# Cumulative decays of an SSD scan through DRAM and a broadcast DMA, in place of a broadcast product on TensorE

## What was changed

The ring goes from four slots to three, and the arena grows by 4096 columns: eight buffers `decay_in`, in which difference, clamp, exponential and product are all done in place. `pe_decay_sums` also makes the cumulative sums with heads on partitions (16 more products of 128 columns), VectorE copies them out, two DMAs write them to a DRAM scratch, and from there each step's four rows are read by one DMA that broadcasts them over the 128 partitions. `spread` is gone, `within` is issued in its own step, and the `gates` projection is issued ahead of the decay sums. SyncE issues the broadcasts after the load of `attkv`, and the loads of `z` and later ones after the last broadcast.

```diff
--- before.py
+++ after.py
@@ -85,10 +85,11 @@
 
 COLS = {"norm1": (0, 8), "norm2": (8, 8), "conv_w": (16, 60), "conv_b": (76, 12), "gate_b": (88, 24)}
 NCOLS = 112
-RING = 4
+RING = 3
 SLOT_W = 512
 EARLY = 8
 NSTREAM = 2
+NDECAY = 8
 
 
 FIRST_MODS = 4
@@ -176,7 +177,7 @@
     "pool_step": "branches_final",
     "pe_step": "modT_full cum_full lg_full logit_full rank_full",
     "act_step": "sp2 ecs_ready gsp ar_ready bme_ready gsq branch_rs sink_exp logit_exp all_stored",
-    "dve_step": "modc_ready neg_ready sp1 da_ready cum_ready wd_pre w_ready gabs ass_ready g_ready btm_ready sp_ready "
+    "dve_step": "modc_ready neg_ready sp1 da_ready cumt_ready cum_ready wd_pre w_ready gabs ass_ready g_ready btm_ready sp_ready "
                 "gss_ready sink_pre merged assigned route_ready last_ready",
 }
 
@@ -192,11 +193,13 @@
                "pool_x": 3 * TT, "wx_ready": 6, "upd_full": 6, "s_ready": 6, "inter_full": 6, "inter_done": 6, "yt_full": 4 * TT}
 FIRST_LAYER.update({sem: len(names.split()) for sem, names in STEPS.items()})
 FIRST_LAYER.update({n: 2 * first for n, first in NORMS.items()})
+FIRST_LAYER.update({f"decay_in{i}": 16 * 8 * TT // NDECAY for i in range(NDECAY)})
+FIRST_LAYER.update({"cum_saved": 32})
 for _names, _n in (
         ("cb_full cbm_ready y_evac b_full b_done kdt_full "
          "kdt_ready kv_full kv_done eb_ready qkd_ready sc_full gy_full gy_done qk_full qk_turned att_prep o_raw o_done", TT),
         ("p_ready yz_ready yt_act yt_dve rows_full row_ready", 2 * TT),
-        ("bc_full diff_done dm_ready e_ready m_ready ymm_done s_full nmax_ready p_exp pt_full pt_ready o_full", 8 * TT)):
+        ("diff_done dm_ready e_ready m_ready ymm_done s_full nmax_ready p_exp pt_full pt_ready o_full", 8 * TT)):
     FIRST_LAYER.update(dict.fromkeys(_names.split(), _n))
 
 
@@ -232,12 +235,13 @@
         tok_id = sb("tok_id", [P, TT], U32)
         zero_idx = sb("zero_idx", [P, NE + XTRA + 1], U32)
         extra = sb("extra", [P, 16], I32)
-        arena = sb("arena", [P, 22528])
+        arena = sb("arena", [P, 26624])
         ps = ctx.enter_context(nc.psum_tensor("ps", [P, 8, 512], F32))
 
 
         x_dram = nc.dram_tensor("x_scratch", (TOK, D), F32).ap()
         mod_dram = nc.dram_tensor("mod_scratch", (NL, 2, NMOD * D), F32).ap()
+        cum_dram = nc.dram_tensor("cum_scratch", (NL, TT, 32, P), F32).ap()
         h_dram = nc.dram_tensor("h_scratch", (TOK, D), F32).ap()
         tok_dram = nc.dram_tensor("tok_scratch", ((NE + XTRA + 1) * CAP, 1), U32).ap()
         y_dram = nc.dram_tensor("y_scratch", (SLOTS, D), F32).ap()
@@ -292,8 +296,9 @@
         xw = [[region(TMP + i * 2048 + d * 1024, 1024) for d in range(2)] for i in range(2)]
         state = region(TMP + 2048, 2, 1024)
         cbm = region(TMP + 4096, 2, 2, P)
-        dd = [region(12288, 512), region(12800, 512), region(TMP + 4608, 512)]
-        mm = [region(13312 + i * 512, 512) for i in range(2)]
+        dd = [region(12288, 512), region(12800, 512)]
+        decay_in = [region(22528 + i * 512, 512) for i in range(NDECAY)]
+        cum_rows = region(13312, 512)
         o = [0]
 
         def sm(*shape):
@@ -445,8 +450,6 @@
         def n_inters(l):
             return sum(b in tiles_of(l) for d in range(2) for b in ORDER[d][1:])
 
-        SPREAD = (3, 4, 7)
-
         def fills(l, step):
 
             groups_ = [("v", t) for t in range(TT)] + [("attq", t) for t in tiles_of(l)]
@@ -488,6 +491,28 @@
                 src, w = block_source(load["owner"], load["block"])
                 dst = ring[:, load["slot"], 0:src.shape[1], 0:w]
                 sp.dma_start(dst, src).then_inc(landed[load["slot"]], 16)
+
+        def sp_decays(sp, l):
+
+            sp.wait_ge(s("cumt_ready", l), count("cumt_ready", l, 1))
+            for d in range(2):
+                sp.dma_start(cum_dram[l, :, d * 16:(d + 1) * 16, :].rearrange("t h s -> h t s"),
+                             view(cum_rows[32 * d:32 * d + 16, :], TT, P)).then_inc(s("cum_saved", l), 16)
+            sp.wait_ge(s("cum_saved", l), count("cum_saved", l, 32))
+            for q, t in enumerate(tiles_of(l)):
+                for k in range(8):
+                    kq = q * 8 + k
+                    if kq >= NDECAY:
+
+                        sp.wait_ge(s("ymm_done", l), count("ymm_done", l, kq - NDECAY + 1))
+                    row = cum_dram[l, t, 4 * k:4 * k + 4, :].rearrange("h s -> (h s)").unsqueeze(0)
+                    sp.dma_start(decay_in[kq % NDECAY], row.to_broadcast([P, 512]))\
+                        .then_inc(s(f"decay_in{kq % NDECAY}", l), 16)
+
+        def loads_through(l, block):
+
+            own_loads = [load for load in loads if load["layer"] == l]
+            return [load["block"][0] for load in own_loads].index(block) + 1
 
         EXPERT = [("w1", 0), ("w3", 0), ("w1", 1), ("w3", 1), ("w2", 0), ("w2", 1)]
 
@@ -831,24 +856,15 @@
             for t in range(TT):
                 pe.matmul(ps[:, 4, t * 64:t * 64 + 16], upper, da[:, t, 0:16], start=True, stop=True)
                 pe.matmul(ps[:, 4, t * 64 + 16:t * 64 + 32], lower, da[:, t, 16:32], start=True, stop=True)
-                ins = pe.matmul(ps[:, 4, t * 64 + 32:t * 64 + 64], ones, da[:, t, :], start=True, stop=True)
+                pe.matmul(ps[:, 4, t * 64 + 32:t * 64 + 64], ones, da[:, t, :], start=True, stop=True)
+                for d in range(2):
+                    ins = pe.matmul(ps[32 * d:32 * d + 16, 5, t * P:(t + 1) * P], da[:, t, d * 16:(d + 1) * 16], tri[d],
+                                    start=True, stop=True)
             ins.then_inc(s("cum_full", l), 1)
 
         def pe_scan(pe, l):
             tiles = tiles_of(l)
             pe.wait_ge(s("ct_done", l), count("ct_done", l, 10))
-
-            def spread(q, t, k):
-                kq = q * 8 + k
-                if kq >= 3:
-
-                    pe.wait_ge(s("diff_done", l), count("diff_done", l, kq - 2))
-                d, quad = k // 4, k % 4
-                for i in range(4):
-                    h = d * 16 + quad * 4 + i
-                    ins = pe.matmul(ps[:, SPREAD[kq % 3], i * P:(i + 1) * P],
-                                    da[:, t, h:h + 1].to_broadcast([P, P]), tri[d], start=True, stop=True)
-                ins.then_inc(s("bc_full", l), 1)
 
             def within(q, t, k):
                 kq = q * 8 + k
@@ -861,11 +877,10 @@
                 for i in range(4):
                     h = quad * 4 + i
                     ins = pe.matmul(ps[:, 5 + h // 8, (h % 8) * SP:(h % 8 + 1) * SP],
-                                    mm[kq % 2][:, i * P:(i + 1) * P], xw[q % 2][d][:, h * SP:(h + 1) * SP],
+                                    decay_in[kq % NDECAY][:, i * P:(i + 1) * P], xw[q % 2][d][:, h * SP:(h + 1) * SP],
                                     start=(d == 0 and h % 8 == 0), stop=(d == 1), skip_group_check=True)
                 ins.then_inc(s("ymm_done", l), 1)
             pe.wait_ge(s("cum_ready", l), count("cum_ready", l, 1))
-            steps = []
             for q, t in enumerate(tiles):
                 if q:
                     pe.wait_ge(s("cbm_ready", l), count("cbm_ready", l, q))
@@ -874,14 +889,9 @@
                                     bcT[:, 2 + g, t * P:(t + 1) * P], start=True, stop=True)
                 ins.then_inc(s("cb_full", l), 1)
                 for k in range(8):
-                    spread(q, t, k)
                     for kind, index in fills(l, q * 8 + k):
                         pe_group(pe, l, kind, index)
-                    steps.append((q, t, k))
-                    if len(steps) > 2:
-                        within(*steps[-3])
-            within(*steps[-2])
-            within(*steps[-1])
+                    within(q, t, k)
 
             pe.wait_ge(s("y_evac", l), count("y_evac", l, len(tiles)))
             pe.wait_ge(s("cbm_ready", l), count("cbm_ready", l, len(tiles)))
@@ -1245,8 +1255,8 @@
             if l == 0:
                 pe.wait_ge(s("ct_done", l), count("ct_done", l, 9))
                 pe_turn_late_mod(pe)
+            pe_group(pe, l, "gates", 0)
             pe_decay_sums(pe, l)
-            pe_group(pe, l, "gates", 0)
             pe_scan(pe, l)
 
             pe.wait_ge(freer(l, "attkv", TT - 1), freed(l, "attkv", TT - 1))
@@ -1353,10 +1363,6 @@
             for i in range(4):
                 a, b = span_of(l) if for_outputs("qk", i) else (0, TOK)
                 act_group(act, l, "qk", i, qkT[:, i, a:b], scale=0.125 if i < 2 else 1.0)
-            act.wait_ge(s("cum_ready", l), count("cum_ready", l, 1))
-            alink(act.activation(ecs[:], cums[:], ACT.Exp))
-            act.wait_ge(s("wd_pre", l), count("wd_pre", l, 1))
-            act.activation(wd[:], wd[:], ACT.Exp).then_inc(s("ecs_ready", l), 1)
             act.wait_ge(stream_full, filled(l, "gates", 0))
             for d in range(2):
                 for half in range(2):
@@ -1364,9 +1370,13 @@
```

(34 more changed lines are left out.)

## The computation

```python
def ssd_chunk_scan(xs, dt, a, bm, cm, h0):
    ...
    def step(h, inp):
        xc, dtc, ac, bc, cc = inp
        cum = jnp.cumsum(ac, axis=1)
        seg = cum[:, :, None, :] - cum[:, None, :, :]
        decay = jnp.exp(jnp.where(causal, seg, -jnp.inf))
        cb = jnp.repeat(jnp.einsum('btgn,bsgn->btsg', cc, bc), SSD_HPG, axis=-1)
        y_intra = jnp.einsum('btsh,bsh,bshp->bthp', cb * decay, dtc, xc)
        bc_h = jnp.repeat(bc, SSD_HPG, axis=2)
        cc_h = jnp.repeat(cc, SSD_HPG, axis=2)
        y_inter = jnp.einsum('bthn,bhpn->bthp', cc_h, h) * jnp.exp(cum)[..., None]
        w = jnp.exp(cum[:, -1:, :] - cum) * dtc
        h_new = jnp.exp(cum[:, -1, :])[:, :, None, None] * h + jnp.einsum('bsh,bshn,bshp->bhpn', w, bc_h, xc)
        return h_new, y_intra + y_inter
```

## Where the time went without the edit

| | |
|---|---|
| median of 3 runs | 3035.35 us (3017.11 to 3071.99) |
| the profiled execution | 3045.0 us, its span 3043.2 us |
| mean granted TensorE clock | 0.908 |
| TensorE busy | 2726.0 us (90%) |
| VectorE / ScalarE / GpSimd busy | 695.4 / 449.0 / 199.5 us |
| DMA | 633.54 MB, mean 208 GB/s |
| products of `spread` | 384 in the two layers, 275 ns each in the median |
| scan of layer 0, from its first `spread` to the last tile's `within` | about 218 to 360 us |
| scan of layer 1 | about 1914 to 1985 us |

### One profiled run, no edit

One profiled execution on the slowest core, in us unless ns is written; L12 is line 12 of the kernel. 1 busy time (PEld: TensorE's weight loads), 2 busy tenths in 40 slices (PEclk: granted clock), 3 DMA queues, 4 the chain that ended last, 5 costly groups with the idle time before them and its releaser, 6 DMA issues.

```text
span 3043.2 us, 59261 instructions
## 1 busy us (share of the span) xinstructions
PE 2726.0 (90%) x27098; PEld 1665.0 (55%) x27098; DVE 695.4 (23%) x1420; ACT 449.0 (15%) x736; POOL 199.5 (7%) x189
## 2 busy tenths in 40 slices
PE   5988998799999979999999759988899859999995
PEld 3456644565444455666666426645578636666663
DVE  3425464221110320000000053455211210000001
ACT  2111131331000200000000032222310100000000
POOL 1011100400000020000000000110200010000000
PEclk9988999679999979999999869988579979999997
DMA  8350010003341369999999722211014369999994
GB/s 326 140 183 28 28 42 28 28 1 139 137 168 62 128 245 406 410 406 395 401 404 399 275 97 76 70 55 56 0 70 154 123 248 415 405 403 408 399 395 174
DMA packets 143217, 633.54 MB, mean 208 GB/s; under 512 B 13696, under 2 KB 28832, under 8 KB 108288
## 3 DMA queue, kind: packets, MB, share of 16 engines
q1 hardware_dynamic: 114832, 575.17, 48.5%
q0 software_dynamic: 13040, 43.36, 4.0%
q10 hardware_dynamic: 15232, 13.38, 1.3%
HBM read 605.00 MB, written 26.86 MB: 208 GB/s over the span
## 4 chain that ended last, share of the span: by engine, by line
PE 79%; DVE 7%; DMA 5%; issue 5%; ACT 2%; POOL 1%; SPq 0%; ACTq 0%; POOLq 0%; DVEq 0%
PE ps L803 31%; PE ps L1128 21%; PE ps L1153 10%; PE ps L1018 2%; PE ps L1042 2%; DMA arena<-in_w 2%; PE ps L988 1%; PE ps L863 1%; PE ps L849 1%; PE ps L1112 1%; DMA ring<-in_w_in 1%; PE ps L1031 1%; PE ps L1021 1%; DMA ring<-in_w_mod 1%; PE ps L1141 1%
## 5 line engine op out<-in xcount | busy, mean ns | idle before, releaser
L1128 PE MATMUL ps<-arena,hT 128*32 128x256 f32 x13056 | 718.5, 382 | 7.4 <-DMA arena<-in_w 5.1
L1128 PEld LDWEIGHTS ps<-arena,hT 128*32 128x32 f32 x13056 | 420.1, 111 | 294.3 <-issue 7.8
L803 PE MATMUL ps<-hT,ring 128*128 128x512 f32 (+1 forms) x1280 | 472.9, 524 | 16.0 <-DVE hT L1544 6.1
L803 PEld LDWEIGHTS ps<-hT,ring 128*128 128x128 f32 x1280 | 244.1, 193 | 221.3 <-issue 194.5
L803 PE MATMUL ps<-ring,hT 128*128 128x512 f32 (+2 forms) x768 | 285.9, 531 | 5.4 <-DVE xb L1746 3.6
L2017 DVE TENSOR_TENSOR hT<-ps,arena 128x768 f32<-128x768 f32 x34 | 32.5, 956 | 1050.5 <-ACT arena L1494 1050.5
L803 PEld LDWEIGHTS ps<-ring,hT 128*128 128x128 f32 x768 | 146.2, 211 | 130.2 <-issue 122.6
L1153 PE MATMUL ps<-arena,hT 128*32 128x256 f32 x3264 | 188.2, 387 | 8.1 <-issue 4.2
L1153 PE MATMUL ps<-xb,hT 128*32 128x256 f32 x3264 | 182.3, 379 | 0.0
L803 PE MATMUL ps<-arena,ring 128*128 128x512 f32 (+1 forms) x512 | 172.9, 486 | 0.0
L1153 PEld LDWEIGHTS ps<-arena,hT 128*32 128x32 f32 x3264 | 104.2, 112 | 79.1 <-issue 13.6
(11 more groups left out here) (286 smaller groups left out, 2376.1 us busy)
## 6 DMA issues: line engine op xcount, KB each, us to landing
arena<-in_w SPq DMA_DIRECT2D x170, 2048.0 KB, 10.3
xb<-in_w SPq DMA_DIRECT2D x34, 2048.0 KB, 10.9
ring<-in_w_in SPq DMA_DIRECT2D x30, 2048.0 KB, 8.4
ring<-in_w_mod SPq DMA_DIRECT2D x24, 2048.0 KB, 12.0
y_scratch<-arena ACTq DMA_DIRECT2D x136, 96.0 KB, 7.8
ring<-in_w_br_c SPq DMA_DIRECT2D x4, 2048.0 KB, 12.7
ring<-in_w_out SPq DMA_DIRECT2D x4, 2048.0 KB, 8.0
ring<-in_w_br_a SPq DMA_DIRECT2D x4, 1024.0 KB, 5.1
```

The costliest lines, as they stand in the source:

```text
L803: ins = pe.matmul(dst, left(k), right(k), start=(k == 0), stop=(k == ks - 1))
L1128: ins = pe.matmul(ps[32 * q:32 * q + 32, 2 + g, m * 256:(m + 1) * 256], xT[:, k, g * 32:(g + 1) * 32], ex_slot[slot][:, kk, q * 256:(q + 1 ...
```

## A guess before measuring

TensorE was taken to set the pace in both scans, with VectorE's work no longer covered; 3035 us less 5 us gained in the scans plus 35 us for the ring gives 3065 us, range 3015 to 3105 us.

## On the chip

Run time went up by 4.2%.

The kernel after takes 3155.72 us in the median of 4 runs (3142.69 to 3167.71), the kernel before beside it 3026.23 us. The ratio is 1.0424, 95% interval 1.0365 to 1.0482: slower by about 130 us. The profiled execution took 3167.57 us, its span is 3165.7 us, 122.5 us above the span shown of before.

The account below looks back on a forecast made before the run.

Parts of the forecast that it names:

- TensorE sets the pace in the scans, and 46 us of broadcast products go: Both scans: TensorE sets the pace; the change takes away 48 x 0.96 = 46 us of products, little reaching the end.
- In layer 0 10 us gained, in layer 1 5 us lost: Scans: layer 0 (32 steps, three boundaries) gains 10 us, layer 1 (16 steps, six fills) loses 5 us: 5 us gained.
- the price of each step's wait for VectorE's three operations: Scans: each step's `within` waits for VectorE's 0.7 + 0.4 + 0.7 us undisturbed, more while GpSimd works on the same memory.
- The start of the scan costs 8 us more: Start of each scan: turned sums, a DMA out and a DMA back precede the first `within`, about 8 us more.
- The tile boundaries cost 3 to 4 us each: Each tile boundary: C·B product only after the last `within`, so TensorE idles 3 to 4 us more than before.
- The ring costs 35 us: Weight loads with three slots: 20 us in layer 0's merge, about 10 in its front, about 5 in the second layer's merge.
- The front of layer 0: Between layer 0's projection blocks: the same late-load pattern as in its merge, about 10 us lost with three slots.
- layer 1's merge: Second layer's merge: the ring of three costs about 5 us.
- The merge of layer 0: Next gate block's load starts one product group (3.4 us) later, beside a `mod` load: 5 us at four boundaries, 20 us.

## Afterwards

### Why the prediction missed: ring, scan and clock

The change made the kernel slower by 130 us (ratio 1.0424) where 30 us and a time of 3065 us were forecast, with 3105 us as the upper bound. **The largest cause is the ring of three in place of four: 57.7 us of the 122.5 us between the two profiled executions.** With that number alone changed in the kernel before, the same stretches grew by 60.0 us and the kernel took 3103.51 us against 3039.94; with four slots put back into the kernel after (and four decay buffers in place of eight) they were within 0.5 us of before. The scans are second, with 38.7 us; there the forecast was wrong in kind.

- **TensorE sets the pace in the scans, and 46 us of broadcast products go: nearly right of the kernel before, not of the kernel after.** Before, TensorE waited 18.5 us for VectorE's products in layer 0 and not at all in layer 1. The broadcast products went, and it waited 41.9 and 23.5 us.
- **In layer 0 10 us gained, in layer 1 5 us lost: wrong.** The scans lost 18.2 and 20.5 us. The step that failed is the price of each step's wait for VectorE's three operations. The wait was named, but the forecast leaves it 1 to 4 us for the 32 steps of layer 0 (31 us of products, less 8 for the start and 9 to 12 for three boundaries, is 11 to 14, and 10 was forecast) and some 9 us for layer 1. That needs a VectorE that works ahead under the 6.87 us projection groups. It did not. ScalarE's program has the evacuation of each group between two exponentials, so the exponential of the next step waits until the group is done, and the steps behind it run at VectorE's 1.7 us in place of the 0.84 us of `within`. With the evacuations queued three exponentials later and nothing else changed, the two scans took 142.3 and 88.3 us in place of 165.4 and 94.8: 29.6 of the 38.7 us. Layer 0's scan was then 4.9 us faster than before, half of the gain that had been forecast for it. Why the same order of ScalarE cost less in the kernel before was not tested; there `within` came two steps behind, and TensorE had the broadcast product to do.
- **Not in the sum: TensorE's clock in the scans.** In the windows below, both scans together, TensorE was idle 50.2 us more after the change, but busy only 11.5 us less although 46 us of products were gone. So an estimated 35 us, the difference of these two, went into doing the remaining products at a lower granted clock: 0.74 in place of 0.91 in layer 0, 0.82 in place of 1.00 in layer 1. A projection group that takes 6.87 us at best took 8.90 to 9.53 us in six of layer 0's eight. Of the 29.6 us that the order on ScalarE gave back, 15.3 us were of this kind, nearly all in layer 0 at 0.78. That the broadcast products had also kept the clock up fits this, but no run tests it alone.
- **The start of the scan costs 8 us more: right in size, for other reasons in part.** The first `within` came 17.4 us after the gates and the sums in place of 9.0 in layer 0, and 16.9 in place of 10.4 in layer 1. The reason given, the DMA out and back, is 5 us. Besides, VectorE's first two differences ran beside GpSimd at 2.4 us each, where the old ones, with an operand in PSUM, took 0.69 us. And the change issues the gates projection ahead of the decay sums: its 5.3 us used to run while VectorE worked on them, and now cover nothing. From the end of the sums themselves the first `within` came only 2.5 us later than before (16.4 us against 13.9). What the start costs with the gates left behind the sums was not tested.
- **The tile boundaries cost 3 to 4 us each: less.** From the last `within` of a tile to the next one it was 8.0 us at layer 0's first boundary and 5.4 at its third, against 6.5 and 3.0 before: 1.5 to 2.4 us more. With the exponentials ahead, starts, boundaries and the lower clock, net of the products saved, still leave the two scans 9.1 us longer than before.
- **The ring costs 35 us: right in its mechanism, mis-sized.** The front of layer 0 was put at 10 us and measured 12.3, layer 1's merge at 5 and measured 6.8. The merge of layer 0 was put at 5 us for each of four boundaries and measured 5.4 to 8.3 us each, 28.7 us for the four: the gate block's load now starts behind a `mod` load that is still under way and takes 10.98 to 11.15 us in place of 7.82 to 9.29. What follows, up to the first expert, was not in the sum and grew by 9.9 us. There the last `mod` load goes out only when an earlier block is done, at 1174.4 us, and SyncE issues the first expert's weights behind it, at 1174.8 us in place of 1054.8. These loads are under way while GpSimd's scatter of the token numbers lands, and GpSimd waited 9.7 us for that landing in place of 1.5 (10.2 us with three slots alone).
- **Not in the sum: the clock in the attention of layer 0, 27.6 us.** Its code was not touched. In both kernels its scores begin at the lower of TensorE's two levels (granted clock 0.50, 1.2 GHz); before, the clock rose about 649 us, 70 us after the first scores' product, and after the change it stayed at 0.50 for over 50 us longer.

Windows over the scans of layer 0 and layer 1: the kernel before, the kernel after, and after with the exponentials ahead (us; busy us and instructions of TensorE, its weight loads, VectorE, ScalarE, GpSimd; granted clock; DMA share, GB/s):

```profile
217.00:364.20 147.20, 126.09 (x664) 90.73 (x656) 73.46 (x112) 26.44 (x44) 21.99 (x13) 0.91 0.11 37
1912.90:1987.20 74.30, 71.92 (x369) 48.06 (x361) 36.33 (x56) 15.17 (x26) 12.60 (x8) 1.00 0.22 74
```

```profile
229.30:394.70 165.40, 119.36 (x407) 75.56 (x407) 75.35 (x117) 24.77 (x42) 26.85 (x14) 0.74 0.24 71
2009.60:2104.40 94.80, 67.17 (x238) 39.75 (x238) 39.55 (x61) 13.49 (x24) 14.27 (x8) 0.82 0.25 82
```

```profile
229.60:371.90 142.30, 105.13 (x407) 68.55 (x406) 74.78 (x117) 24.88 (x42) 26.77 (x14) 0.78 0.26 83
1994.30:2082.60 88.30, 66.12 (x239) 39.43 (x239) 39.29 (x61) 13.71 (x24) 14.31 (x8) 0.81 0.28 88
```

Windows of the kernel before and of the kernel after over the attention of layer 0 (the same columns):

```profile
580.00:650.00 70.00, 68.64 (x206) 45.08 (x202) 16.75 (x46) 20.62 (x65) 22.17 (x14) 0.51 0.00 1
650.00:700.00 50.00, 44.22 (x252) 32.99 (x252) 19.02 (x37) 18.26 (x40) 3.25 (x7) 0.93 0.04 11
```

```profile
610.00:680.00 70.00, 68.64 (x203) 45.30 (x202) 16.75 (x46) 20.62 (x65) 21.96 (x14) 0.50 0.00 1
680.00:734.00 54.00, 54.00 (x156) 35.50 (x154) 9.66 (x21) 11.64 (x28) 0.00 (x0) 0.50 0.00 0
```

TensorE does nearly the same products in the first 70 us (206 and 203), and in the next window of after it is busy throughout and still at 0.50. The Trainium skill, "TensorE: Matmul & The Clock Gate", section "What's actually happening", gives these two levels and ties them to how busy the engine has been; the traces agree on the levels, but here the engine was busy for 54.00 of 54.00 us and stayed at the lower one, and no run shows why the rise comes so late.

Whether the change causes this stretch is open. With three slots alone it took 202.2 us too; with four put back it took 174.5 us, and 200.6 us with the exponentials ahead besides; in the unchanged kernel a pause of VectorE of about 14 us ahead of the scan left it at 174.5 us, and one of about 24 us made it 182.1 us and took 23.4 us off the attention of layer 1. So it can change without any change to the ring or to the scan's code, and it moves the total by some 25 us either way. The kernel before has two groups of times on one chip, 3006 and 3008 against 3036 to 3044 us; that the same thing separates them is not shown. Only the 96 us of ring and scans are shown to be the change's own; the rest of the 130 us is not settled.

### What to carry to other kernels

Ask what a buffer is paid with: one ring slot given up for decay buffers cost 60 us in stages that never see them. Before trusting that deep buffers let an engine run ahead, follow every engine in the loop in its own program order; here one evacuation queued between two exponentials on ScalarE took 29.6 us. And ask what a product taken off the busiest engine was covering: here 46 us of products went, and the engine then stood idle 50 us longer and did the rest at a lower granted clock.

### What was not expected of the hardware

VectorE's difference takes 0.69 us both when it reads PSUM (before) and when it reads SBUF (after), but beside GpSimd the two differ. Lines of the two kernels' difference (duration min/median/max in ns, first and last start):

```profile
L1609 DVE TENSOR_TENSOR arena<-ps,small x48: 676/691/692, 219.3 to 1975.5; 128x512 f32<-128x512 f32 x48
```

```profile
L1621 DVE TENSOR_TENSOR arena<-arena,small x48: 676/685/2424, 237.2 to 2085.0; 128x512 f32<-128x512 f32 x48
```

With one operand in PSUM none of the 48 was stretched, though seven ran while GpSimd was multiplying; with both in SBUF eight ran so, and they took 1.19 to 2.42 us. The Trainium skill, "SBUF — State Buffer", section "SBUF: two separate sides", says that a VectorE operation with two SBUF inputs excludes a GpSimd operation that reads SBUF for the whole instruction; the traces agree. Moving the cumulative sums from PSUM to SBUF thus put one more operation of each step in GpSimd's way.

The broadcast itself is cheap: 256 KB to 128 partitions landed 3.3 us after its issue in the median, and with eight buffers VectorE waited 2.7 us in all for it in the scan of layer 0.
